# The first loads of an eight-core decoder kernel cut otherwise, and its engines' orders redone

**Profile.** The page is one execution under the profiler, slowest core; times in us unless marked ns, Lnnn a source line. Parts: engine busy times, 40 slices in busy tenths (PEclk is TensorE's granted clock), DMA queues, the critical chain, the costliest instruction groups (busy, mean ns, idle before and its releaser), DMA issues.

```text
span 423.6 us, 6920 instructions; the slowest of 8 cores (419.0 to 423.6 us)
## 1 busy us (share of the span) xinstructions
PE 402.2 (95%) x2674; PEld 354.2 (84%) x2674; DVE 311.7 (74%) x598; ACT 262.0 (62%) x451; POOL 21.2 (5%) x45
## 2 busy tenths in 40 slices
PE   8787999999999999998999999999999999999990
PEld 3666776777996886776999999999999999999990
DVE  2825968999999978789998777777777766555314
ACT  2537869999857789999777444544544545444301
POOL 0300100150000001000000000000000000000001
PEclk9999999999999999999999999999999999999997
DMA  7996599340003423229883665555455456552002
GB/s 173 320 278 184 190 278 343 134 140 0 2 1 86 119 95 117 69 91 272 268 233 123 201 198 196 165 188 186 173 191 193 160 160 226 180 183 96 2 0 101
DMA packets 20448, 66.85 MB, mean 158 GB/s; under 512 B 2668, under 2 KB 2828, under 8 KB 20416
## 3 DMA queue, kind: packets, MB, share of 16 engines
q1 hardware_dynamic: 15840, 53.52, 40.3%
q0 software_dynamic: 3280, 10.75, 7.9%
q10 hardware_dynamic: 1296, 2.15, 1.8%
HBM read 65.19 MB, written 1.34 MB: 157 GB/s over the span
## 4 chain that ended last, share of the span: by engine, by line
PE 65%; ACT 13%; DMA 11%; DVE 8%; issue 1%; DVEq 0%; ACTq 0%; POOL 0%; SPq 0%
PE bank L608 19%; PE bank L609 19%; PE bank L610 19%; DMA row<-in_x_tok 4%; PE bank L685 4%; PE bank L646 3%; DMA raw_b<-in_xh 2%; DMA xrow<-in_x_tok 2%; DMA raw_a<-in_wx 2%; ACT s_p L1070 2%; ACT s_p L1077 1%; DVE x_lo L1327 1%; DVE qq L1430 1%; ACT xrow L956 1%; ACT qq L1042 1%
## 5 line engine op out<-in xcount | busy, mean ns | idle before, releaser
L979 ACT ACTIVATE w_hi<-w_raw 128x1024 fp32r<-128x1024 f32 (+1 forms) x76 | 78.8, 1036 | 86.5 <-PE bank L610 86.5
L1320 DVE TENSOR_TENSOR w_lo<-w_raw,w_hi 128x1024 fp32r<-128x1024 f32 (+1 forms) x76 | 90.5, 1191 | 14.8 <-ACT w_hi L979 14.8
L608 PE MATMUL bank<-u_hi,w_hi 128*128 128x260 f32 x352 | 99.7, 283 | 0.4 <-DVE u_lo L1809 0.3
L609 PE MATMUL bank<-u_lo,w_hi 128*128 128x260 f32 x352 | 99.4, 282 | 0.0
L610 PE MATMUL bank<-u_hi,w_lo 128*128 128x260 f32 x352 | 99.3, 282 | 0.0
L608 PEld LDWEIGHTS bank<-u_hi,w_hi 128*128 128x128 f32 x352 | 66.2, 188 | 0.9 <-DVE u_lo L1809 0.8
L608 PE MATMUL bank<-x_hi,wx_hi 128*128 128x512 f32 (+2 forms) x160 | 60.3, 377 | 6.5 <-DVE x_lo L1327 4.9
L610 PEld LDWEIGHTS bank<-u_hi,w_lo 128*128 128x128 f32 x352 | 66.3, 188 | 0.0
L609 PEld LDWEIGHTS bank<-u_lo,w_hi 128*128 128x128 f32 x352 | 66.1, 188 | 0.0
L609 PE MATMUL bank<-x_lo,wx_hi 128*128 128x512 f32 (+2 forms) x160 | 55.8, 349 | 0.0
L610 PE MATMUL bank<-x_hi,wx_lo 128*128 128x512 f32 (+2 forms) x160 | 55.6, 348 | 0.0
(11 more groups left out here) (223 smaller groups left out, 666.7 us busy)
## 6 DMA issues: line engine op xcount, KB each, us to landing
w_raw<-in_units SPq DMA_DIRECT2D x70, 512.0 KB, 4.5
w_raw<-in_units SPq DMA_DIRECT2D x16, 448.0 KB, 4.0
xrow<-in_x_tok POOLq DMA_DIRECT2D x12, 512.0 KB, 6.2
xo<-in_xl SPq DMA_DIRECT2D x4, 516.0 KB, 17.4
raw_b<-in_xh SPq DMA_DIRECT2D x8, 256.0 KB, 10.5
raw_a<-in_wx ACTq DMA_DIRECT2D x8, 256.0 KB, 12.0
row<-in_x_tok POOLq DMA_DIRECT2D x4, 512.0 KB, 18.7
raw_a<-in_xh SPq DMA_DIRECT2D x4, 512.0 KB, 13.9
```

The costliest lines, as they stand in the source:

```text
L608: MM(out, wh, xh, start=first, stop=False)
L609: MM(out, wh, xl, start=False, stop=False)
L979: A(dst[:, 0:m], raw(n)[:, 0:m], ACT.Copy).then_inc(whi_ready, 1)
L1320: TT(dst[:, 0:m], raw(n)[:, 0:m], hi[:, 0:m], ALU.subtract).then_inc(w_ready, 1)
```

**Starting point.**

- time, median of 3 runs: 427.68 us (424.81 to 428.63)
- the profiled execution: its time, its span: 425.74 us, 423.6 us
- PE (TensorE matmul) busy: 402.2 us, 95%
- DVE (VectorE) busy: 311.7 us, 74%
- ACT (ScalarE) busy: 262.0 us, 62%
- chain of waits that ended last: PE 65%, ACT 13%, DMA 11%, DVE 8%
- moved by DMA: 66.85 MB, mean 158 GB/s

**Reference program.**

```python
u = _rmsnorm(x, g_mix)
z = u @ w_in + b_in
q, k, v, xb, yb = jnp.split(z, [Q_END, K_END, V_END, X_END], axis=-1)
...
xc, nconv = _causal_conv(xb, conv_prefix, conv_w, conv_b)
lru, nh = _rg_lru(xc, h0, w_a, b_a, w_i, b_i, lam)
mix = jnp.concatenate([attn, lru * jax.nn.gelu(yb)], axis=-1)
h = x + mix @ w_out + b_out
gate, up = jnp.split(_rmsnorm(h, g_ffn) @ w_ffn_in, [D_FF], axis=-1)
y = h + (jax.nn.silu(gate) * up) @ w_ffn_out
```

**Change tried.** wx is loaded in four pieces of 1, 1, 2 and 4 tiles in place of eight; the first block of x in five pieces in place of eight. The small vectors (`vec`) go from the head of ScalarE's queue to the head of SyncE's. The orders of the loads and of the instructions on TensorE, ScalarE and VectorE are redone, no instruction is added or taken away but one wait in `smp_attend`. Shown are the loads, the first part of each engine's order and the end of attention on TensorE; the rest are moves of the same kind.

```diff
@@ -55,10 +55,11 @@
 RING_S = 6
 XC = 4
 XH = 8
-HEAD_PARTS = tuple((i, i + 1) for i in range(8))
+WX_PARTS = ((0, 1), (1, 2), (2, 4), (4, 8))
+X0_PARTS = ((0, 1), (1, 2), (2, 4), (4, 6), (6, 8))
 HEAD_BUSY = 1
 PAIRS = ((0, 2), (2, 4), (4, 6), (6, 8))
-X_PARTS = (HEAD_PARTS, PAIRS, PAIRS)
+X_PARTS = (X0_PARTS, PAIRS, PAIRS)
@@ -283,7 +284,7 @@
         raw_in = [sem(f"raw_in{i}") for i in range(2 * RING)]
         whi_ready = sem("whi_ready")
         w_ready = sem("w_ready")
-        wx_in = [sem(f"wx_in{i}") for i in range(len(HEAD_PARTS))]
+        wx_in = [sem(f"wx_in{i}") for i in range(len(WX_PARTS))]
@@ -432,6 +433,8 @@
 
         @block.sync
         def _(sp):
+            sp.dma_start(vec[:, :], vecs).then_inc(vec_in, 16)
+
@@ -464,9 +467,6 @@
             load_x(0, 2)
             load_x(0, 3)
             load_x(0, 4)
-            load_x(0, 5)
-            load_x(0, 6)
-            load_x(0, 7)
             load_x(1, 0)
             load_x(1, 1)
@@ -476,12 +476,12 @@
             load_x(2, 1)
             load_x(2, 2)
             load_unit(0)
+            load_unit(1)
+            load_x(2, 3)
             load_last(1)
-            load_unit(1)
             load_last(2)
+            load_unit(2)
             load_last(3)
-            load_x(2, 3)
-            load_unit(2)
             load_unit(3)
@@ -565,16 +565,16 @@
                 pool.wait_ge(xz_done, LC * 5)
                 pool.dma_start(hT[:, :, :], xl[:, :, REST:LASTW]).then_inc(res_in, 16)
 
+            load_ident()
             load_rows(0)
             load_rows(1)
             load_rows(2)
             load_rows(3)
-            load_ident()
             load_rows(4)
             load_rows(5)
             load_rows(6)
+            load_rows(7)
             load_gates()
-            load_rows(7)
             load_rows(8)
             load_rows(9)
@@ -759,6 +759,7 @@
 
             def smp_attend():
                 pe.wait_ge(smp_dve, 4)
+                pe.wait_ge(v_ready, 1)
                 for g in range(NKV):
                     d = slice(g * HEAD, (g + 1) * HEAD)
@@ -805,31 +806,31 @@
             x_step(1, 1)
             x_step(1, 2)
             x_step(1, 3)
+            x_step(1, 4)
             gates(0)
-            x_step(1, 4)
+            x_step(1, 5)
             along(1)
+            x_step(1, 6)
             gates(1)
-            x_step(1, 5)
-            x_step(1, 6)
+            x_step(1, 7)
             gates(2)
-            x_step(1, 7)
             gates(3)
             x_step(2, 0)
+            gates(4)
             x_step(2, 1)
-            gates(4)
             x_step(2, 2)
+            along(3)
             x_step(2, 3)
             gates(5)
             x_step(2, 4)
-            along(3)
             gates(6)
             x_step(2, 5)
             x_step(2, 6)
             along(2)
             x_step(2, 7)
             x_step(3, 0)
...
-            in_unit(7)
-            gates(19)
             smp_probs_T()
             scores(3)
+            smp_attend()
             attend(0)
-            smp_attend()
             in_unit(8)
             probs_T(2, 0)
+            attend(1)
+            probs_T(2, 1)
             in_unit(9)
-            probs_T(2, 1)
-            attend(1)
+            attend(2)
             probs_T(3, 0)
-            attend(2)
+            out_unit(0, 0, 2)
             probs_T(3, 1)
-            out_unit(0, 0, 2)
             out_unit(1, 0, 2)
             attend(3)
             out_unit(2, 0, 2)
-            out_unit(3, 0, 2)
             out_unit(0, 2, 4)
             out_unit(2, 2, 4)
             out_unit(1, 2, 4)
+            out_unit(3, 0, 2)
             out_unit(0, 4, 8)
+            out_unit(3, 2, 4)
             out_unit(1, 4, 8)
             out_unit(2, 4, 8)
-            out_unit(3, 2, 4)
             out_unit(3, 4, 8)
             out_unit(4, 0, 8)
@@ -938,8 +939,7 @@
         def _(act):
             A = nc.scalar.activation
             chain = Chain(act, act_chain)
-            act.dma_start(vec[:, :], vecs).then_inc(vec_in, 16)
-            for j, (lo, hi) in enumerate(HEAD_PARTS):
+            for j, (lo, hi) in enumerate(WX_PARTS):
                 c = slice(lo * BLK, hi * BLK)
                 act.dma_start(raw_a[:, c], wx[:, c]).then_inc(wx_in[j], 16)
@@ -964,7 +964,7 @@
                 A(std_x[:, m0:n], sum_x[:, m0:n], ACT.Sqrt, bias=eps_t[:, 0:1], scale=1.0 / DM).then_inc(std_ready, 1)
 
             def split_wx(kt):
-                part = [lo <= kt < hi for lo, hi in HEAD_PARTS].index(True)
+                part = [lo <= kt < hi for lo, hi in WX_PARTS].index(True)
                 act.wait_ge(wx_in[part], 16)
@@ -1121,81 +1121,81 @@
             A(std_x[:, 0:1], eps_t[:, :], ACT.Exp)
             act.wait_ge(vec_in, 16)
 
+            split_wx(0)
             x_tile(0)
+            split_wx(1)
             x_tile(1)
-            split_wx(0)
+            split_wx(2)
             x_tile(2)
-            split_wx(1)
-            split_wx(2)
             split_wx(3)
             x_tile(3)
-            lam_exp()
+            x_tile(4)
             split_wx(4)
-            x_tile(4)
+            x_tile(5)
             split_wx(5)
-            x_tile(5)
+            split_wx(6)
+            split_wx(7)
+            x_tile(6)
+            x_tile(7)
             rows(0)
-            x_tile(6)
             rows(1)
-            split_wx(6)
-            x_tile(7)
             rows(2)
-            split_wx(7)
+            x_tile(8)
             rows(3)
             stds(0)
-            x_tile(8)
+            x_tile(9)
+            x_tile(10)
             keep_along(0)
             rows(4)
-            x_tile(9)
-            x_tile(10)
+            rows(5)
             x_tile(11)
-            rows(5)
             x_tile(12)
             x_tile(13)
             x_tile(14)
+            rows(6)
             x_tile(15)
+            rows(7)
             x_tile(16)
+            stds(1)
+            lam_exp()
             x_tile(17)
-            rows(6)
-            rows(7)
-            stds(1)
+            rows(8)
             decay(0)
+            rows(9)
             x_tile(18)
-            rows(8)
+            keep_along(1)
...
@@ -1597,203 +1597,203 @@
             setup_1()
             split_wx(0)
             x_tile(0)
+            split_wx(1)
+            split_wx(2)
             x_tile(1)
             x_tile(2)
-            split_wx(1)
-            split_wx(2)
             split_wx(3)
             x_tile(3)
-            setup_2()
             x_tile(4)
             split_wx(4)
-            x_tile(5)
             split_wx(5)
             split_wx(6)
+            x_tile(5)
             x_tile(6)
             x_tile(7)
             split_wx(7)
             rstds(0)
             x_tile(8)
+            x_tile(9)
             z_block(0)
-            x_tile(9)
             tap(0)
+            tap(1)
+            taps(0, 1)
             x_tile(10)
+            taps(1, 1)
+            tap(2)
             x_tile(11)
-            taps(0, 1)
+            taps(0, 2)
+            taps(2, 1)
+            taps(1, 2)
+            tap(3)
+            taps(0, 3)
             x_tile(12)
-            taps(0, 2)
+            taps(3, 1)
+            taps(2, 2)
+            taps(1, 3)
             x_tile(13)
             x_tile(14)
             x_tile(15)
-            tap(1)
-            taps(0, 3)
+            rstds(1)
+            setup_2()
             x_tile(16)
-            tap(2)
...
```

More of the change, by code:

```diff
@@ L830, in _ @@
             x_step(3, 0)
+            x_step(3, 1)
             gates(7)
-            x_step(3, 1)
             x_step(3, 2)
@@ L841, in _ @@
             x_step(4, 1)
+            gates(9)
             x_step(4, 2)
-            gates(9)
             x_step(4, 3)
@@ L846, in _ @@
             x_step(4, 5)
+            gates(10)
             x_step(4, 6)
-            gates(10)
             x_step(4, 7)
@@ L853, in _ @@
             in_unit(1)
+            gates(13)
             in_unit(2)
-            gates(13)
+            gates(14)
             scores(0)
-            gates(14)
             in_unit(3)
@@ L861, in _ @@
             in_unit(4)
+            gates(16)
             in_unit(5)
             probs_T(0, 0)
+            gates(17)
             smp_scores()
-            gates(16)
+            in_unit(6)
             probs_T(0, 1)
-            in_unit(6)
-            gates(17)
+            scores(2)
+            gates(18)
             probs_T(1, 0)
-            scores(2)
+            in_unit(7)
+            probs_T(1, 1)
+            gates(19)
             values_T()
-            probs_T(1, 1)
-            gates(18)
-            in_unit(7)
-            gates(19)
             smp_probs_T()
             scores(3)
+            smp_attend()
             attend(0)
-            smp_attend()
             in_unit(8)
             probs_T(2, 0)
+            attend(1)
+            probs_T(2, 1)
             in_unit(9)
-            probs_T(2, 1)
-            attend(1)
+            attend(2)
```

(227 more changed lines are left out.)

9 lines of the change are left out of this document (removed).

**Estimate beforehand.** The kernel was taken to wait for first inputs where loads change, and to be limited by TensorE almost everywhere else. Head 2.2 us plus filler 1.3 us made 3.5 us off 427.7: 424.2 us, range 418.5 to 429.0.

**Outcome.** The edit cost 0.55% of the run time.

| | before | after |
|---|---|---|
| time, median of 20 runs each | 426.91 us | 429.97 us |
| ratio after/before | | 1.0055 (95% interval 1.0038 to 1.0072) |
| the profiled execution: its time, its span | 425.74 us, 423.6 us | 428.71 us, 426.5 us |
| PE busy | 402.2 us | 404.4 us |
| DVE, ACT busy | 311.7, 262.0 us | 312.1, 261.7 us |

The kernel became slower by half a per cent; 424.2 us was forecast.

The account below looks back on a forecast made before the run.

Parts of the forecast that it names:

- TensorE's 2.7 us wait at 30 us: Block 0: putting the token rows' Squares behind block 0's splits takes away TensorE's longer wait, up to 2.7 us.
- The start comes 1 us earlier: Kernel start: five fewer DMA issues free ScalarE earlier, but VectorE's setup waits for small vectors; 1 of 2.2 us taken.
- The wider loads cost 1.5 us: Block 0: wx tile 4 comes only with tile 7, wx tile 2 is split before x tile 1; 1.5 us charged.
- So the head gives 2.2 us: Head of the kernel: sum of its terms, 2.7 + 1.0 - 1.5 = 2.2 us gained.
- The output projection's pieces stand as filler at 190 us: From 190 to 200 us: pieces needing no recurrent columns fill TensorE's 1.8 us idle; 1.3 us counted.
- In between the engines are nearly full: Between head and late filler: VectorE and ScalarE nearly full, so an earlier start need not all arrive; no size given.
- The strongest way to the other side: Four-tile wx load shares DMA engines with token rows, lands some 6 us late: 432.5 us; slower by over 1%: 0.14.

**Why the prediction was wrong.**

The main cause of the measured slowdown: the new loads gain a little, and the redone orders behind block 0 lose more, in two places, by new waits of TensorE. The places are the middle (from block 0's norm factors to the first of the other input columns) and the late part (from there to the feed-forward). With only the new loads and block 0's order the kernel takes 0.9978 of before. With everything it takes 1.0055. With the late part's order put back it takes 0.9994. With three moves in the middle (two gates taken apart on TensorE, VectorE's low splits of x tiles 12 to 15 ahead of the taps, the setup of the recurrence's constants back in the head) it takes 0.9991, and with these and the late order put back 0.9962.

Point by point:

- *TensorE's 2.7 us wait at 30 us, for weight splits that stood behind the Squares of the token rows, goes away.* The mechanism was right: between 25 and 35 us no core of the changed kernel waits. The size was off, because it was read from the slowest core of one execution. Over that stretch the eight cores of the kernel before waited 2.72, 0.56, 1.10, 0, 0.25, 0, 0 and 1.74 us, 0.8 on average.
- *The start comes 1 us earlier.* Right: the first product of x starts at 11.3 us in place of 12.4, the mean of the cores.
- *The wider loads cost 1.5 us, by the four-tile load of wx.* The size was too large and the place wrong: from 15 to 25 us the cores wait 0 to 1.9 us, 0.6 on average, and the longest wait is on x tiles (16.26 us from the issue of one x load to its landing on core 7), not on wx.
- *So the head gives 2.2 us.* Measured 0.8 us at the end of block 0, from one trace of each kernel; 0.64 us in the mean span with the new loads and block 0's order alone (421.55 to 420.91), in whose trace block 0 ended only 0.2 us earlier. So the 2.2 us were about three times too large. Part of the 0.64 us may be the clock rather than the start: the cores with a lowered mean clock fell from 2.2 to 0.25 in a run (last section). That was not separated.
- *The output projection's pieces stand as filler at 190 us and give 1.3 us.* This step failed. The diff adds hardly any filler: one piece (`out_unit(0, 0, 2)`) goes one place ahead, and another (`out_unit(3, 0, 2)`) goes back. And a piece needs weights that now come late: the other input columns, whose end frees the loads of these weights, take 59.0 us from first to last in place of 56.0, because `attend(1)` and `probs_T(2, 1)`, with a wait of 1.62 us for ScalarE, now stand ahead of the last of them. TensorE waits 1.3 to 2.0 us for the weights, by core. From 175 to 210 us it idles 3.9 us on the mean core, in place of 2.2. With the late order of before these waits are gone (2.25 us) and the ratio falls by 0.0061, from 1.0055 to 0.9994.
- *In between the engines are nearly full, so an earlier start need not all arrive.* The step that was missing stands here: the new order of the middle was not priced at all, although the diff shows it. Gates 2 and 3 of block 0 now stand side by side on TensorE, with no x step between. The second needs the banks that ScalarE is still reading, which is 1.45 us on every core where nothing else comes to it. VectorE's low splits of tiles 12 to 15 stand behind taps, and most loads of block 2 stand in the queue behind one that waits for the last of them. On core 0 that one starts 16.4 us after the first norm-factor matmul (50.63 - 34.2) in place of 11.1 (49.30 - 38.2); the loads land late, hold up ScalarE, and make the wait up to 3.4 us. Three of the eight cores then had their clock halved for a time. The middle grew from 94.9 to 97.3 us, the mean of the cores.
- *The strongest way to the other side: the four-tile load of wx lands 6 us late.* It was not that: with the loads and block 0's order alone the time falls by 0.22%. They are not free, though: in that trace three cores wait 1.5 to 2.0 us for ScalarE's reading of the gates between 60 and 75 us, behind a late x load, which the kernel before did for 0.49 us at most.

Shown by runs: that the net loss lies in the two later orders and not in the loads; that the gates side by side make 1.45 us and the late splits most of the rest of that wait; that the late order costs about as much as the middle. Read from traces, but not run by itself: that `attend(1)` and `probs_T(2, 1)` ahead of the last other input column make these columns 3 us longer (7.3 us from the last but one to the last, 4.05 with the order of before, on every core). Not settled: how much of the total is the halved clock and how much the wait before it. That the middle's old order gives back less (1.0029) than the three moves (0.9991), at about the same mean span, must come from the slowest core of each run; in the profiled execution with the old middle, ScalarE on the two slowest cores (spans 427.2 and 427.4 us) waited 5.8 and 5.9 us for one x load.

**What to carry to other kernels.**

Price every move that a diff makes on the engine that is busy all the time, not only the ones whose waits the page shows: two instructions that share a buffer with a slower reader, put side by side, are a wait that no row of before can show. Read a wait on all cores before it is counted: here the slowest core of one execution had more than three times the mean. A filler helps only if its own inputs are there; look up what its loads wait for.

**What the runs showed of the hardware.**

On some cores a short wait of TensorE was followed by half its clock. In the changed kernel core 0 waited 2.39 us and then had a granted 0.85 and 0.81 over two stretches of 5 us, 0.50 in each us from 69 to 71; core 3 waited 2.84 us in two pieces between 60 and 70 us and kept 1.00. With the late part's order put back, cores 4, 5 and 7 fell after 2.3 to 2.4 us, and core 1 waited 4.4 us in two pieces and kept 1.00. So in these traces the length of the wait alone does not tell which core falls. The four gate matmuls that ran into the lower level took 3.29 us in place of 1.9. Core 0, the gates before, in and behind the fall (start, duration, the wait before it in brackets):

```profile
63.67 1.96 PE L646 MATMUL bank<-xc,gates_w 128*128 128x512 f32 x4
68.01 3.29 PE L646 MATMUL bank<-xc,gates_w 128*128 128x512 f32 x4 [2.39 <-ACT ii L1022]
74.26 1.88 PE L646 MATMUL bank<-xc,gates_w 128*128 128x512 f32 x4
```

The Trainium skill, "TensorE: Matmul & The Clock Gate", Part 1, tells of a gate that lets the array run at 1.2 or 2.4 GHz by how busy it has lately been; the granted 0.50 and 1.00 agree with these two levels. A mean granted clock under 0.9895 marks, in the trace of the changed kernel, the three cores that fell. In the runs it had 3.2 of the eight cores of the changed kernel, 2.2 to 2.6 of the kernel before, 1.8 with the late part's order put back, 1.1 with the middle's, 0.75 with the three moves in the middle, and 0.25 with the new loads and block 0's order alone. The time is that of the slowest of eight, so one such core is enough: in the changed kernel 97.2 us in the middle for a core that waited 2.84 us without a fall, 98.5 for one that waited 2.5 with it.
